# Three exponential buffers in turn in the attention of a two-layer diffusion trunk

### Which function is being tuned?

```python
def _attend(q, k, v):
    ...
    def one(qi):
        s = jnp.einsum('bqhd,bkhd->bhqk', qi, k).astype(jnp.float32) * scale
        pr = jax.nn.softmax(s, axis=-1)
        return jnp.einsum('bhqk,bkhd->bqhd', pr.astype(v.dtype), v)
...
def _layer(x, mod, p, cache=None):
    ...
    br = jnp.stack([o_a * jax.nn.silu(z_a), o_b * jax.nn.silu(z_b), o_c * jax.nn.silu(z_c)], axis=2)
    yb = jnp.einsum('btnw,nwd->btnd', br, p['w_branch'])
    gates = jax.nn.sigmoid(gl.reshape(B, T, N_BRANCH, D_MODEL))
    y = jnp.sum(gates * yb, axis=2) @ p['w_o']
    x = x + gate * y
```

### What does the change do?

A third `PT` buffer is added and the three are used in turn, so the exponential of item i waits for PV of item i-3 where it waited for PV of item i-2. The three buffers take 6,144 bytes for each partition, the size of the four buffers of `qf` and `kf`. Nothing else is changed: not the order of the matmuls, the score banks, the `ps` banks or VectorE's part.

```diff
-        PT = [r.buf([1024], BF16) for i in range(2)]
+        PT = [r.buf([1024], BF16) for i in range(3)]
...
-                        x = pe.matmul(out=po[:], lhsT=v_and_ones(kb + b, h), rhs=PT[idx % 2][:, b * 512:(b + 1) * 512],
+                        x = pe.matmul(out=po[:], lhsT=v_and_ones(kb + b, h), rhs=PT[idx % 3][:, b * 512:(b + 1) * 512],
                                       start=(kb + b == 0), stop=(kb + b == 9))
...
                     w.wait_ge(*pe_attn.at("S", l, idx))
-                    if idx >= 2:
-                        w.wait_ge(*pe_attn.at("PV", l, idx - 2))
-                    act.activation(out=PT[idx % 2], in_=SP2.tile("S", l, idx)[:], func=AF.Exp, scale=SC).then_inc(*act_attn.up(("PT", l, idx)))
+                    if idx >= 3:
+                        w.wait_ge(*pe_attn.at("PV", l, idx - 3))
+                    act.activation(out=PT[idx % 3], in_=SP2.tile("S", l, idx)[:], func=AF.Exp, scale=SC).then_inc(*act_attn.up(("PT", l, idx)))
```

### What did one profiled run look like?

One profiled execution on the slowest core, in us unless ns is written; L12 is line 12 of the kernel. 1 busy time (PEld: TensorE's weight loads), 2 busy tenths in 40 slices (PEclk: granted clock), 3 DMA queues, 4 the chain that ended last, 5 costly groups with the idle time before them and its releaser, 6 DMA issues.

```text
span 1676.3 us, 35340 instructions; the slowest of 8 cores (1666.8 to 1676.3 us)
## 1 busy us (share of the span) xinstructions
PE 1337.1 (80%) x13140; PEld 830.9 (50%) x13140; DVE 956.0 (57%) x1632; ACT 697.4 (42%) x1356; POOL 489.8 (29%) x576
## 2 busy tenths in 40 slices
PE   0766589988678786699977769899886888778998
PEld 0544233556377676444444432245645777663443
DVE  0458378044757777525554667843465777672456
ACT  3457587454223322222233678845522333222220
POOL 0124100133466555200001340002326656541000
PEclk9999799989789988799989989999997999878999
DMA  9900854821000011535516006025200000026452
GB/s 214 138 16 15 101 51 42 95 33 13 13 2 28 2 28 27 83 57 76 76 26 107 23 10 87 1 37 81 27 1 14 3 27 28 27 34 106 76 76 101
DMA packets 92439, 83.89 MB, mean 50 GB/s; under 512 B 8048, under 2 KB 85872, under 8 KB 92272
## 3 DMA queue, kind: packets, MB, share of 16 engines
q0 software_dynamic: 65728, 58.04, 26.8%
q1 hardware_dynamic: 26544, 23.59, 4.9%
HBM read 128.90 MB, written 10.75 MB: 83 GB/s over the span
## 4 chain that ended last, share of the span: by engine, by line
PE 60%; DVE 12%; issue 10%; ACT 7%; DMA 6%; POOL 4%; DVEq 0%; another core or an unknown queue 0%; ACTq 0%; POOLq 0%
PE pp L796 8%; PE pp L524 5%; PE pp L442 4%; PE pp L704 4%; PE pp L791 4%; PE pp L698 4%; PE ps L544 3%; DVE arena L1117 3%; PE pp L571 3%; PE pp L806 3%; DMA wr<-w_mod 3%; DVE arena L1125 2%; PE ps L796 2%; ACT arena L963 2%; DMA wm<-w_mod 2%
## 5 line engine op out<-in xcount | busy, mean ns | idle before, releaser
L963 ACT ACTIVATE arena<-pp 128x1024 bf16<-128x1024 f32 x160 | 161.0, 1023 | 39.4 <-PE ps L544 29.4
L1117 DVE TENSOR_TENSOR arena<-pp,arena 128x512 f32<-128x512 f32 (+2 forms) x125 | 81.7, 654 | 120.4 <-ACT arena L1098 112.5
L796 PE MATMUL pp<-hT,wr 128*128 128x512 bf16 x616 | 148.5, 385 | 1.5 <-DMA wr<-w_in 1.5
L1280 DVE RECIPROCAL scr<-ps 64x512 f32<-64x512 f32 x32 | 107.4, 3355 | 52.5 <-PE ps L544 51.8
L1601 POOL DMA_DIRECT2D wr<-w_in x32 | 28.3, 888 | 358.1 <-PE pp L791 109.5
L524 PE MATMUL pp<-arena 100*128 100x512 bf16 x320 | 99.9, 396 | 25.6 <-ACT arena L963 13.4
L1098 ACT ACTIVATE arena<-pp 128x512 f32<-128x512 f32 x77 | 46.0, 597 | 148.8 <-PE pp L796 146.8
L544 PE MATMUL ps<-arena 128*128 128x512 bf16 x320 | 98.6, 390 | 1.4 <-ACT arena L963 1.3
L796 PEld LDWEIGHTS pp<-hT,wr 128*128 128x128 bf16 x616 | 60.9, 99 | 77.1 <-issue 6.3
L1128 DVE TENSOR_REDUCE arena<-scr 128x8 f32<-128x768 f32 (+2 forms) x68 | 50.4, 742 | 71.1 <-ACT scr L998 66.6
L1117 DVE TENSOR_TENSOR arena<-arena 128x512 f32<-128x512 f32 (+4 forms) x166 | 80.2, 502 | 7.8 <-DVE arena L1117 0.8
(11 more groups left out here) (350 smaller groups left out, 3223.6 us busy)
## 6 DMA issues: line engine op xcount, KB each, us to landing
wr<-w_in POOLq DMA_DIRECT2D x28, 1024.0 KB, 14.1
wm<-w_mod POOLq DMA_DIRECT2D x16, 512.0 KB, 7.8
wr<-w_br POOLq DMA_DIRECT2D x6, 1024.0 KB, 10.8
wr<-w_mod POOLq DMA_DIRECT2D x4, 1024.0 KB, 39.6
x<-xin SPq DMA_DIRECT2D x8, 512.0 KB, 18.4
wr<-w_o POOLq DMA_DIRECT2D x4, 1024.0 KB, 12.7
y<-x SPq DMA_DIRECT2D x8, 512.0 KB, 2.6
nckv<-arena SPq DMA_DIRECT2D x16, 128.0 KB, 1.7
```

Of the source, the lines that this page charges most:

```text
L796: x = pe.matmul(out=gl[:], lhsT=wgp[:, kc, (oc_ % 4) * 128:(oc_ % 4 + 1) * 128], rhs=hT[:, kc, hf * 512:(hf + 1) * 512], start=(kc == 0), ...
L963: act.activation(out=PT[idx % 2], in_=SP2.tile("S", l, idx)[:], func=AF.Exp, scale=SC).then_inc(*act_attn.up(("PT", l, idx)))
L1117: return dve.tensor_tensor(out=out, in0=in0, in1=in1, op=op)
L1280: dve.reciprocal(out=rden[own], in_=po[ones]).then_inc(*dve_attn.up())
```

### How long did it take before?

| | us |
|---|---|
| median of 3 runs | 1675.16 |
| lowest, highest | 1673.39, 1676.53 |
| profiled execution, its own time | 1677.98 |
| its span, slowest core (6) | 1676.3 |
| busy in the span: TensorE, VectorE, ScalarE | 1337.1 (80%), 956.0 (57%), 697.4 (42%) |
| S of both layers, line 524, 320 matmuls | 99.9 busy |
| PV of both layers, line 544, 320 matmuls | 98.6 busy |
| exponentials of both layers, line 963, 160 of 128x1024 | 161.0 busy |
| reciprocals of both layers, line 1280, 32 of 64x512 | 107.4 busy |

### What happened to the run time?

The kernel now needs 1.2% less time.

| | before | after |
|---|---|---|
| median of 4 runs, us | 1674.87 | 1655.18 |
| lowest, highest, us | 1673.39, 1676.53 | 1654.13, 1656.77 |
| ratio to before | | 0.9883, 95% interval 0.9866 to 0.9900 |
| span of the profiled execution, slowest core, us | 1676.3 (core 6) | 1652.5 (core 1) |
| median span of die 0, of die 1, us | 1667.6, 1672.8 | 1649.6, 1647.8 |

The change takes 19.7 us off. Every engine issues the same instructions in the same order as before; only when the exponentials may start is changed. They answer to the earlier trace rows: exponentials, one S and one PV, then VectorE.

What follows compares the result with a forecast made beforehand. Attention was taken as bound by a ring of waits through PV, then by VectorE's normalization once a third buffer removed PV; 10 us in layer 1 and 7 us in layer 0 sum to 17 us, giving 1658 us, range 1653 to 1666.

Steps and rivals of the forecast that it cites:

- The ring: Attention: exponential, S, PV and hand-overs total 2.29 us for two items; the third buffer removes PV, leaving 1.86, 0.93 an item.
- The next limit: Attention: VectorE's normalization, about 5.05 us with hand-over per five items, becomes the limit, so items settle near 1.01 us.
- The size in layer 1: Layer 1's attention: fifteen groups go from 5.72 to about 5.05 us, less a little lead, giving 10 us.
- The size in layer 0: Layer 0's attention: gain ahead of the weight piece at 207.75 us is lost; some 60 items behind it give 7 us.
- six periods of nine items: Layer 0, behind the weight piece at 207.75 us: six periods of 1.2 us gain each give 7 us.
- The load of the pieces' weights: Layer 0: a wm load takes 7.9 us, about 9.1 with piece and GpSimd's issue for nine items; today nine take 10.5.
- VectorE's 9.3: Layer 0: VectorE's pace with the small pieces, 9.3 us for nine items, much as the load's 9.1.
- The gain stays: After attention: projections keep TensorE busy and their loads are triggered by its end, so the gain is kept.
- The way to a slower kernel: Denser matmuls bring later lowered clock and PSUM contention slows VectorE's reciprocals: 1680 us; chance of slower 0.02.

### Why was the prediction right?

The prediction was 1658 us, 1653 to 1666, and the kernel takes 1655.18 us, where it took 1674.87. **The main cause: with two buffers of exponentials PV stood in the ring of waits, and the third buffer took it out.** S is the matmul of the scores of an item, PV the one that multiplies their exponentials with v. The exponential of item i+2 had to wait until PV of item i had freed its buffer, and PV stands behind S of item i+2 in TensorE's order. With three buffers in place but that one wait put back, the kernel took 1674.71 us, a ratio of 0.9995 (0.9974 to 1.0016) to before.

Point by point:

- *The ring.* Forecast: the steps of the ring sum to 2.29 us for two items with PV in it (1.145 an item), and to 1.86 without (0.93 an item). The trace of before has two exponentials every 2.29 us, and the third buffer gives starts 0.93 us apart as long as nothing else holds them. This was right. ScalarE's own pace is close behind: back to back two exponentials start 0.92 us apart. That it is the ring and not ScalarE shows only by a hair, in the kernel with three buffers and half of each reciprocal, where S starts alternately 0.92 and 0.94 us apart. The Trainium skill, "ScalarE: Activation LUTs", section "What ACT_TABLE_LOAD costs", puts an ACTIVATE with immediate scale and bias at 186 ns + 0.833 ns an element and lets neighbours overlap by about 93 ns. By that, as an estimate, 1024 columns take 1.04 us and can start 0.95 us apart; the traces show 1.02 and 0.92 us.
- *The next limit.* Forecast: VectorE's normalization, 5.05 us a head and query half, stops the pace at 1.01 us an item. It was right: reciprocals start 5.04 to 5.07 us apart in layer 1, with no idle time between, and TensorE waits 12 times for the last product of a normalization. With the reciprocal over only 256 of its 512 columns (the others are left undone) the items of layer 1 ran at 0.93 us and the kernel took 1645.6 us in a single execution; the cores of die 0 took 1635.6 to 1643.2 us, all below the 1644.9 to 1655.1 of the kernel after. With the same cut and two buffers it took 1676.33 us, a ratio of 1.0007 (0.9995 to 1.0020). So VectorE is the limit with three buffers, and was none with two.
- *The size in layer 1.* Forecast 10 us; the span of its exponentials fell by 10.2 us on core 6 (91.9 to 81.7). With the later wait in layer 1 alone the kernel took 1663.24 us, 11.7 less than before, with an interval of about 6 to 14 us.
- *The size in layer 0.* In layer 0 TensorE has a small piece of layer 1's modulation to do after every ninth item, and at the second of these pieces, at 207.75 us, it waits long for the load of its weights. Forecast: 7 us behind this piece, nothing ahead of it. Nothing outside the spread of the cores was gained ahead of it: from the first S to that piece the cores' medians are 35.2 us before and 34.7 after, and TensorE only waits longer for the load, 11.31 us on core 6 in place of 10.58. Behind it the gain was 8.1 us (72.6 to 64.5, medians of eight cores). This term was mis-sized. The sum counted six periods of nine items, and on core 6 these fell by 7.0 us, as forecast (from the piece that waits to the last piece, 65.1 to 58.1 us). The items after the last weight piece, whose time fell too, from 9.0 to 7.3 us on core 6 (last matmul of the piece to last PV), had no share of their own.
- *The load of the pieces' weights.* Forecast: a load takes 7.9 us, with its piece and GpSimd's issue 9.1 us for nine items, a second limit just below VectorE's 9.3. This step failed: in the kernel after, no load is a limit behind the long wait, for on all eight cores each later piece starts 0.42 to 0.44 us after its S, as soon as TensorE's order lets it. The 7.9 us is the median of one core; six of the eight cores of the kernel before have medians of 5.7 to 6.1 us, and the same core has 5.6 after. With the shortened reciprocal nine items took 8.70 us where loads landed early, and 9.0 and 8.85 where they landed after 7.8 and 7.4 us and held the piece; so such a limit exists, but only on a core with late loads, and below VectorE's pace. With three buffers nine items with their small piece take 9.42 us (five periods between GpSimd's issues, 217.09 to 264.17 us, on core 6). That is VectorE's pace in the main, as the shortened reciprocal brought it down, but not VectorE's alone: it is idle for 0.2 to 0.4 us behind each piece, mostly waiting for a PV that the piece has put off. The sum was not hurt, as it had VectorE's 9.3 beside it.
- *The gain stays.* It did. The stretch between the two attentions has a median of 717 us before and after, and the one behind layer 1's attention 582.9 and 580.1. The way to a slower kernel, a lowered clock later and slower reciprocals, did not come: the medians of the granted clock are 0.929 and 0.927 on the two dies before, 0.928 and 0.931 after, and a reciprocal takes 3.36 us in both.

The measured 19.7 us is 1.4 us more than 10.2 and 8.1 together. It lies inside the interval of the ratio, which allows 17 to 22 us. In the profiled executions the stretch behind layer 1's attention is 2.8 us shorter after (582.9 to 580.1), more than the 1.4 us; but with the later wait in layer 1 alone that stretch took 582.6 us, so no run puts it to a cause.

The Trainium skill, "Perfetto Trace Analysis", section "Optimization Strategy", reads the same gap repeated on an engine that should be full as a possible sign that there are too few buffers for the next tile. The 0.35 us wait of ScalarE for PV before every second exponential of layer 0 was such a gap, and the third buffer did remove it. The Trainium skill, "Perfetto Trace Analysis", section "Identifying the Most-Contended Engine", looks for the limit by occupancy for VectorE and ScalarE, and for TensorE by other measures; here VectorE and ScalarE stand at 92.4% and 93.0% of a stretch after the change (TensorE at 92.5%), and the measurement decides: ScalarE is the busiest of them, and the waits and the run with less work on VectorE single out VectorE.

### What carries over to other kernels?

Write down the ring of waits between two engines, step by step from the timeline, before counting buffers: a buffer is worth adding when its release stands last in the ring, and the new pace is the sum of the ring without that step. Then compare the new pace with every engine that consumes the result, per group of items, and with its hand-over; here a consumer with 12% slack (5.05 of 5.72 us) gave the gain its size, 1.145 to 1.01 where the ring would allow 0.93. Take the duration of a load from several cores before it enters a sum as a limit.

### What did the runs show of the hardware?

- A reciprocal of float32 from PSUM took 3.355 us for 64x512 and 1.755 us for 64x256: (3.355 - 1.755) / 256 = 6.25 ns for each column, where a product of two tensors of 64x512 took 0.69 us in all. Two thirds of the whole normalization (4.94 us) are the reciprocal.
- Exponentials evenly spaced at 1.145 us and exponentials in pairs every 2.29 us are the same ring, at the same pace: the timeline shows the first as one row without idle time (14 in 15.91 us) and the second as pairs with a 0.35 us wait. The row without idle time hid as much waiting as the other.
- The same 512 KB load landed 5.7 to 6.1 us after its issue (medians) on six cores and after 7.0 and 7.9 us on cores 7 and 6, in the profiled execution of the kernel before; with the third buffer in place but its wait put back, cores 1 and 2 were the late ones, with 7.0 us each.
